# Attention with the probabilities as the stationary operand, and score items of 128x1536 in a ring of two

## The chip, the cores and the metric

The kernel is one program that runs on the 8 NeuronCores of one Trainium2 chip, one launch for the whole block. Each core has TensorE (PE, the matrix engine; its weight loads are listed apart as PEld), VectorE (DVE), ScalarE (ACT), GpSimd (POOL), SyncE (SP, which here only issues transfers) and 16 DMA engines. The on-chip memory SBUF and the accumulator memory PSUM both have 128 partitions; PSUM holds 8 banks of 512 float32 numbers a partition. The metric is the device time of the slowest core, in microseconds (us). The cores don't talk to each other: core c works on batch c // 4 and owns a quarter of its 8192 tokens (2048 tokens), but makes the keys and values of the whole sequence itself.

## What is computed

A hybrid encoder block: latent attention (MLA) and bidirectional retention in parallel, merged with gates, then a SwiGLU feed-forward. The attention part, which the change touches:

```python
def mla_attention(...):          # 8 heads, 8192 keys, 96 = 64 + 32 (rotary) dims for q and k, 64 for v
    ...
    def attend(q_blk):
        s = jnp.einsum('bhqd,bhkd->bhqk', q_blk, k) * scale
        p = jax.nn.softmax(s, axis=-1)
        return jnp.einsum('bhqk,bhkv->bhqv', p, v)
    ...
# around it:
y_a = o_a.astype(x.dtype) @ w_mla_out
merged = gates[..., :D] * y_a + gates[..., D:] * y_b      # y_b: retention
x = x + merged.astype(x.dtype) @ w_out
x = x + (jax.nn.silu(gate) * up) @ w_down                 # gate, up from rms_norm(x) @ w_gate_up
```

Since queries and keys are normalised, the softmax needs no maximum: the kernel takes exp of the scores, multiplies by the values, and divides by the sum of the exponentials at the end.

## The kernel before

The program has stages, each written out by hand for every engine, with semaphores between the engines. Stage 1 (to about 615 us) reads all tokens and makes the latent `ckvn` (128 x 8192, bf16), the turned queries (`OA` for even heads, `QTodd` for odd ones, 96 x 2048 each) and retention states. Stage 3 is the attention (615 to 1625 us). Stage 2 (after it, in spite of its number) is the retention over the core's own tokens, then come the merge and the feed-forward.

**The attention** loops over 8 heads, 4 query blocks of 512 queries each and 64 key tiles of 128 keys: 2048 steps. A query block of one head is a unit (32 of them). The kernel works in items of two steps, 1024 items `n`:

- `("s", n)`, line 962: two matmuls of 512 columns give the scores with keys on the partitions and the 512 queries along the columns, 128x1024 float32, two PSUM banks.
- exp, line 985: one ACT instruction turns them into probabilities `pt` (128x1024 bf16, three buffers).
- `("p", n)`, line 974: two matmuls of 512 columns with `Vp` (128 keys x 128: 64 value columns beside 64 columns of ones) as the stationary operand and `pt` as the moving one. They add up in one bank over the 64 key tiles of a unit; two banks (6 and 7) take turns by unit. The output has the value dims on 64 partitions and the sum of the exponentials, 64 times, on the other 64.
- at the end of a unit DVE takes the reciprocal of the sums (line 1025, 64x512) and multiplies (line 1027), which writes the output turned as the next stage wants it, into `OA`, over the queries of that block that are no longer wanted.

**Keys and values are made during the attention.** `("k", h, s)`, line 946: two matmuls give 1024 columns of a head's keys, DVE adds the rotary part (line 997, with factors `rkb` that SP's queue broadcasts from DRAM, line 914) and scales the rest out of PSUM (line 999). `("v", p, s)`, line 953: eight matmuls of 128 columns give the values of two heads for 8 key tiles, and DVE copies them in two instructions (lines 1006, 1007).

**The order** is one list, `order3`, that all engines walk through. Head 0's keys and values are made among its own first items, those of head h+1 during head h. Items s, k and v share **one ring of three places** of two banks each (`pair3`, banks 0 to 5): whoever comes next takes the next place, and PE waits until the work that had it three slots ago has been read. The scores run two items ahead of the probabilities: PE's row is s(n+2), p(n), s(n+3), p(n+1), and so on. DVE also makes `h_own` (normalised own tokens, line 1012) for stage 2 in 32 pieces. GpSimd's transfers of stage 2's weights wait for scores of certain items.

The semaphore `exp` counts finished exps, `pv` finished p items, `o` finished units, `kh` and `vh` finished keys and values.

## Time and profile before

| | before |
|---|---|
| median of the runs shown | 2674.1 us (2 runs, 2670.5 to 2677.7) |
| the profiled execution's own time | 2670.7 us |
| its span, slowest core (core 1) | 2669.1 us (cores 2654.2 to 2669.1) |
| PE / PEld / DVE / ACT / POOL busy | 89% / 40% / 42% / 56% / 13% |
| mean granted TensorE clock of the cores | 0.954 to 0.960 |
| attention, first exp to last PV matmul | 628.3 to 1624.9 us |

The span runs from the first to the last instruction of the core; the measured time is 1.6 us longer. Busy times are unions of intervals. A matmul's end is modelled, so that matmuls that follow each other closely overlap in the records: their pace is read from the starts, not from their lengths. An idle time is followed by what ended it.

### The profile page before, as it was taken

How to read it: one execution, taken by the hardware profiler on the slowest of the kernel's cores; microseconds unless marked ns; L12 is line 12 of the kernel's file. 1: busy time of each engine (PE TensorE's matmuls, PEld its weight loads, DVE VectorE, ACT ScalarE, POOL GpSimd, SP SyncE). 2: the span in 40 equal slices, each digit the busy share in tenths (PEclk: the TensorE clock that was granted, in tenths of full speed). 3: DMA queues.
4: the chain of work that ended last, by engine and by line, in shares of the span. 5: the costliest groups of instructions: out<-in, count | busy, mean ns of one | idle time of the engine just before them, and what ended most of it. 6: DMA issues, size and time to landing. Idle time of an engine off the chain costs nothing.

```text
span 2669.1 us, 36770 instructions; the slowest of 8 cores (2654.2 to 2669.1 us)
## 1 busy us (share of the span) xinstructions
PE 2367.8 (89%) x11834; PEld 1060.1 (40%) x11834; DVE 1120.8 (42%) x1703; ACT 1494.1 (56%) x2189; POOL 352.3 (13%) x428
## 2 busy tenths in 40 slices
PE   1466889887999999999999999988799879999998
PEld 0133444442434433433343333444444334444443
DVE  1655666657423332443333223466433342232323
ACT  1664455445999999999999995455411132101010
POOL 0142200010000000000000003567500001010110
PEclk9668999997999999999999999999899999999999
DMA  7532334312101110111111201000321333253535
GB/s 181 165 105 70 106 133 145 131 64 76 58 22 42 31 48 23 45 32 36 34 34 48 40 16 32 17 1 15 65 45 28 48 95 32 28 47 32 49 34 144
DMA packets 126328, 160.11 MB, mean 60 GB/s; under 512 B 76592, under 2 KB 79168, under 8 KB 125248
## 3 DMA queue, kind: packets, MB, share of 16 engines
q1 hardware_dynamic: 52864, 120.74, 14.2%
q0 software_dynamic: 73280, 37.03, 11.4%
q8 instruction: 102, 1.67, 0.3%
q14 instruction: 82, 0.67, 0.1%
HBM read 185.58 MB, written 8.66 MB: 73 GB/s over the span
## 4 chain that ended last, share of the span: by engine, by line
PE 69%; DVE 10%; ACT 7%; issue 5%; POOL 5%; DMA 3%; SPq 0%; DVEq 0%; ACTq 0%; POOLq 0%
PE psum L82 37%; PE psum L974 14%; PE psum L962 13%; ACT pt L985 4%; DVE rec L1025 2%; POOL gS L1130 1%; DMA posi<-posT 1%; PE psum L946 1%; POOL rr L1176 1%; DMA xs<-xT 1%; POOL OBt L1181 1%; DMA yT<-f 1%; PE psum L528 1%; POOL Qr L1137 1%; DVE y L1436 1%
## 5 line engine op out<-in xcount | busy, mean ns | idle before, releaser
L985 ACT ACTIVATE pt<-psum 128x1024 bf16<-128x1024 f32 x1024 | 951.9, 1135 | 57.5 <-PE psum L962 49.0
L974 PE MATMUL psum<-pt,Vp 128*128 128x512 bf16 x2048 | 615.0, 381 | 0.6 <-ACT pt L985 0.6
L962 PE MATMUL psum<-OA,Kh 96*128 96x512 bf16 x1024 | 309.6, 383 | 14.2 <-DVE Kh L999 10.8
L962 PE MATMUL psum<-QTodd,Kh 96*128 96x512 bf16 x1024 | 306.9, 380 | 5.8 <-DVE Kh L999 5.4
L974 PEld LDWEIGHTS psum<-pt,Vp 128*128 128x128 bf16 x2048 | 165.9, 97 | 298.8 <-issue 203.7
L1695 ACT ACTIVATE f<-psum 128x512 f32<-128x512 f32 x88 | 52.5, 597 | 350.9 <-PE psum L82 350.9
L1025 DVE RECIPROCAL rec<-psum 64x512 f32<-64x512 f32 x32 | 107.4, 3355 | 271.1 <-PE psum L974 270.9
L999 DVE SCALAR_TENSOR_TENSOR Kh<-psum,gg,rkb 64x1024 bf16<-64x1024 f32 x64 | 81.7, 1276 | 311.5 <-PE psum L946 311.0
L82 PE MATMUL psum<-x1n,wgu 128*128 128x512 bf16 x960 | 209.8, 381 | 0.0
L82 PE MATMUL psum<-wvall,xgb 128*128 128x512 bf16 x768 | 174.9, 381 | 0.0
L1708 DVE TENSOR_TENSOR actT<-psum,f 128x512 bf16<-128x512 f32 x88 | 60.9, 692 | 238.1 <-PE psum L82 238.1
L962 PEld LDWEIGHTS psum<-OA,Kh 96*128 96x128 bf16 x1024 | 99.1, 98 | 143.1 <-issue 38.1
L663 ACT CAST vt<-psum 128x512 bf16<-128x512 f32 x96 | 51.7, 589 | 182.7 <-PE psum L528 174.5
L82 PE MATMUL psum<-actT,wdn 128*128 128x512 bf16 x704 | 152.4, 379 | 0.0
L962 PEld LDWEIGHTS psum<-QTodd,Kh 96*128 96x128 bf16 x1024 | 98.9, 97 | 131.8 <-issue 23.6
L82 PE MATMUL psum<-wc,xgb 128*128 128x160 bf16 (+1 forms) x512 | 77.3, 305 | 75.7 <-DVE xgb L692 75.7
L82 PEld LDWEIGHTS psum<-x1n,wgu 128*128 128x128 bf16 x960 | 94.3, 98 | 114.2 <-issue 1.9
L1552 ACT ACTIVATE f<-psum 128x512 f32<-128x512 f32 x64 | 38.1, 597 | 152.0 <-PE psum L82 152.0
L1116 POOL DMA_DIRECT2D wv<-wvall x1 | 0.6, 604 | 884.2 <-PE psum L962 884.2
L82 PE MATMUL psum<-h_own,w 128*128 128x512 bf16 x512 | 116.7, 381 | 0.0
L82 PEld LDWEIGHTS psum<-wvall,xgb 128*128 128x128 bf16 x768 | 75.7, 99 | 93.1 <-issue 4.6
L82 PE MATMUL psum<-wkall,xgb 128*128 128x512 bf16 x384 | 103.6, 418 | 0.0
(242 smaller groups left out, 2994.3 us busy)
## 6 DMA issues: line engine op xcount, KB each, us to landing
xs<-xT SPq DMA_DIRECT2D x192, 256.0 KB, 4.0
xr<-xR SPq DMA_DIRECT2D x64, 512.0 KB, 4.3
rkb<-rkd SPq DMA_DIRECT2D x64, 384.0 KB, 3.5
yT<-f SPq DMA_DIRECT2D x32, 256.0 KB, 3.5
wgu<-wgu POOLq DMA_DIRECT2D x30, 256.0 KB, 6.5
w<-w POOLq DMA_DIRECT2D x8, 512.0 KB, 8.5
wgu_c<-wgu POOLq DMA_DIRECT2D x14, 256.0 KB, 6.8
wdn<-wdown POOLq DMA_DIRECT2D x16, 224.0 KB, 6.2
```

The source lines that it names most:

```text
L82: last = pe.e.matmul(out, lhsT=l, rhs=r, start=(i == 0), stop=(i == n - 1))
L528: m = pe.e.matmul(TT[:, p * 256:(p + 1) * 256], lhsT=kro[t % 2][:, 2 * p:2 * p + 2, :].rearrange("p h c -> p (h c)"), rhs=vt1[t % 2][:, p ...
L663: a.copy(out=vt1[i % 2][:, half * 512:(half + 1) * 512], in_=rb("V", i, half)).then_inc(*C.inc("vcopy", 2 * i + half))
L946: m = pe.e.matmul(pair3(e)[0:64, i * 512:(i + 1) * 512], lhsT=wkvbk[:, h * 64:(h + 1) * 64], rhs=ckvn[:, s * 1024 + i * 512:s * 1024 + (i ...
L962: m = pe.e.matmul(pair3(e)[:, i * 512:(i + 1) * 512], lhsT=Kh2[h % 2][:, kt * 128:(kt + 1) * 128], rhs=QT(h)[0:96, qb * TB:(qb + 1) * TB], ...
L974: m = pe.e.matmul(po3(u), lhsT=Vp[:, kt, (h % 2) * 64:(h % 2) * 64 + 128], rhs=pt3[n % 3][:, i * 512:(i + 1) * 512], start=(kt == 0), stop ...
L985: a.activation(out=pt3[n % 3][:], in_=pair3(("s", n))[:], func=AF.Exp).then_inc(*C.inc("exp", n))
L999: v.scalar_tensor_tensor(out=kh[0:64, cs], in0=pair3(e)[0:64, :], scalar=gg[:, 0:1], in1=rkb[mk % 2][0:64, :], op0=ALU.mult, op1=ALU.mult) ...
L1025: v.reciprocal(out=rec3[o, :], in_=po3(u)[d, :]).then_inc(*C.inc("rec", u))
L1552: a.activation(out=F4[2 * (n % 2) + i][:], in_=bank4("g%d" % i, n), func=AF.Sigmoid).then_inc(*C.inc("gate", (n, i)))
L1695: act.e.activation(out=F5[u % 3][:], in_=bank5(n), func=AF.Silu).then_inc(*C.inc("silu", (f0, i)))
L1708: v.tensor_tensor(out=actT[:, ci, b * TB:(b + 1) * TB], in0=bank5(n + 1), in1=F5[u % 3][:], op=ALU.mult).then_inc(*C.inc("act", (f0, i)))
```

## The change

Attention only; the arithmetic on each number stays, and the operand roles of the second matmul are swapped.

- **Items of three steps.** An item is now 128x1536 (three banks), 683 of them (the last has two steps); they run on across the borders of query blocks and heads, so that a unit (64 steps) can end inside an item. Two places of three banks (banks 0 to 5) take turns (`triple3`). s(m) waits for exp(m-2). The exp is one instruction of 1536 columns.
- **Probabilities stationary.** In p(m), each step becomes four matmuls: 128 queries of `pt` (128 keys x 128 queries) are loaded as weights, and 65 columns move (64 value columns and one of ones, `Vp[:, kt, h % 2, 0:65]`). The output has queries on the partitions: four groups of 128 columns in bank 6 (`PO3`), of which 65 are used. There is **one** such bank, so the first matmul of a unit waits until DVE has taken the unit before (`o`).
- **The end of a unit** on DVE: a reciprocal of 128x4 and one multiplication 128x256 into `OT` (queries on partitions, two heads side by side). A `t` work then turns 128x512 back into `OA`: four matmuls with the identity (`turned_heads`) and a DVE copy (`heads_back`), 16 times. The last (`LAST3`) stands in stage 2, behind its second K2 group.
- **Keys and values** are made in halves: 512 columns of keys (16 per head), 4 key tiles of values (16 per pair of heads, one DVE copy each), in a bank of their own (bank 7, `WORK3`), which t works use too. Each k, v or t waits until DVE has read the one before it. In head 0 they stand between s and p; later ones (`later3`) stand behind p, at other places than before.
- The weight transfers of stage 2 wait for the scores of the items that answer to those of before.

```diff
-    ps4 = [stack.enter_context(nc.psum_tensor("psum%d" % i, [128, 1024], F32)) for i in range(4)]
+    psum = stack.enter_context(nc.psum_tensor("psum", [128, 4096], F32))
+    ps4 = [psum[:, i * 1024:(i + 1) * 1024] for i in range(4)]
...
-    rec3 = sb("rec", [128, TB], F32)
+    rec3 = sb("rec", [128, 2, 4], F32)
+    mem.top = AFTER + 2 * 1024
     Kh2 = [sb("Kh%d" % i, [96, NT], BF16) for i in range(2)]
-    Vp = sb("Vp", [128, 64, 192], BF16)
-    pt3 = [sb("pt%d" % i, [128, 1024], BF16) for i in range(3)]
+    VW = 66
+    Vp = sb("Vp", [128, 64, 2, VW], BF16)
+    OT = sb("OT", [128, 16, 128], BF16)
+    pt3 = [sb("pt%d" % i, [128, 1536], BF16) for i in range(3)]
...
-        order3.append(("p", n_))
+        if h_ < 7 and 33 <= i_ < 97 and i_ % 4 == 1:
+            later3.append((2 * n_ + 1, ("k", h_ + 1, (i_ - 33) // 4)))
+        if h_ % 2 == 1 and h_ < 7 and i_ >= 97 and i_ % 2 == 1:
+            later3.append((2 * n_ + 1, ("v", h_ // 2 + 1, (i_ - 97) // 2)))
+        if h_ % 2 == 1 and i_ % 32 == 8 and i_ > 32:
+            later3.append((2 * n_ + 1, ("t", h_ // 2, i_ // 32 - 1)))
+        if h_ % 2 == 0 and h_ and i_ == 8:
+            later3.append((2 * n_ + 1, ("t", h_ // 2 - 1, 3)))
         if n_ >= 20 and n_ % 30 == 20 and n_ < 980:
-            order3.append(("h", n_ // 30 // 8, n_ // 30 % 8))
+            later3.append((2 * n_ + 1, ("h", n_ // 30 // 8, n_ // 30 % 8)))
+    order3 = [("k", 0, 0), ("s", 0), ("k", 0, 1), ("s", 1), ("v", 0, 0), ("k", 0, 2)]
+    ks_, vs_, at_ = 3, 1, 0
+    for m_ in range(NI3):
+        if m_ + 2 < NI3:
+            order3.append(("s", m_ + 2))
+        while vs_ < 16 and 4 * vs_ <= 3 * m_ + 5:
+            order3.append(("v", 0, vs_))
+            vs_ += 1
+        while ks_ < 16 and 4 * ks_ <= 3 * m_ + 14:
+            order3.append(("k", 0, ks_))
+            ks_ += 1
+        order3.append(("p", m_))
+        while at_ < len(later3) and later3[at_][0] <= 3 * m_ + 2:
+            order3.append(later3[at_][1])
+            at_ += 1
+    LAST3 = ("t", 3, 3)
+    order3.append(LAST3)
+    work3 = [e for e in order3 if e[0] in ("k", "v", "t")]
+    place3 = {e: r for r, e in enumerate(work3)}
+    PO3, WORK3 = bank(6), bank(7)
+    def triple3(m):
+        return psum[:, (m % 2) * 1536:(m % 2) * 1536 + 1536]
...
-            if e[0] == "k":
+            if e[0] == "k" and e[2] % 2 == 0:
...
-                    sp.wait_ge("kh", mk - 2)
-                sp.wait_ge("rkd", s // 2)
-                row = (s // 2) * 128 + h * 16 + (s % 2) * 8
+                    sp.wait_ge("kh", 2 * (mk - 2) + 1)
+                sp.wait_ge("rkd", s // 4)
+                row = (s // 4) * 128 + h * 16 + (s // 2 % 2) * 8
...
+    def turned_heads(pe, e):
+        _, p, qb = e
+        pe.wait_ge(*taken3(work3[place3[e] - 1]))
+        pe.wait_ge("o", (2 * p + 1) * 4 + qb)
+        for j in range(4):
+            m = pe.e.matmul(WORK3[:, j * 128:(j + 1) * 128], lhsT=OT[:, 4 * qb + j, :], rhs=ident[:], start=True, stop=True)
+        m.then_inc(*C.inc("t_ps", p * 4 + qb))
...
+        for e in order3[:-1]:
+            if place3.get(e, 0) > 0:
+                pe.wait_ge(*taken3(work3[place3[e] - 1]))
...
-                for i in range(2):
-                    m = pe.e.matmul(pair3(e)[0:64, i * 512:(i + 1) * 512], lhsT=wkvbk[:, h * 64:(h + 1) * 64],
-                                    rhs=ckvn[:, s * 1024 + i * 512:s * 1024 + (i + 1) * 512], start=True, stop=True)
-                m.then_inc(*C.inc("k_ps", h * 8 + s))
+                pe.e.matmul(WORK3[0:64, :], lhsT=wkvbk[:, h * 64:(h + 1) * 64], rhs=ckvn[:, s * 512:(s + 1) * 512],
+                            start=True, stop=True).then_inc(*C.inc("k_ps", h * 16 + s))
...
+            elif e[0] == "t":
+                turned_heads(pe, e)
...
+                m = e[1]
+                if m >= 2:
+                    pe.wait_ge("exp", m - 2)
+                for i, st in enumerate(steps3(m)):
+                    h, qb, kt = st // 256, st // 64 % 4, st % 64
+                    pe.wait_ge("kh", h * 16 + kt // 4)
+                    q = pe.e.matmul(triple3(m)[:, i * 512:(i + 1) * 512], lhsT=Kh2[h % 2][:, kt * 128:(kt + 1) * 128],
                                     rhs=QT(h)[0:96, qb * TB:(qb + 1) * TB], start=True, stop=True)
-                m.then_inc(*C.inc("scores", n))
+                q.then_inc(*C.inc("scores", m))
...
-                if kp == 0 and u >= 2:
-                    pe.wait_ge("o", u - 2)
-                for i in range(2):
-                    kt = kp * 2 + i
-                    m = pe.e.matmul(po3(u), lhsT=Vp[:, kt, (h % 2) * 64:(h % 2) * 64 + 128], rhs=pt3[n % 3][:, i * 512:(i + 1) * 512],
-                                    start=(kt == 0), stop=(kt == 63))
-                m.then_inc(*C.inc("pv", n))
+                m = e[1]
+                pe.wait_ge("exp", m)
+                    pe.wait_ge("vh", (h // 2) * 16 + kt // 4)
+                    if kt == 0 and u >= 1:
+                        pe.wait_ge("o", u - 1)
+                    for j in range(4):
+                        q = pe.e.matmul(PO3[:, j * 128:j * 128 + 65], lhsT=pt3[m % 3][:, i * 512 + j * 128:i * 512 + (j + 1) * 128],
+                                        rhs=Vp[:, kt, h % 2, 0:65], start=(kt == 0 and j == 0), stop=(kt == 63), skip_group_check=True)
+                    if kt == 63:
+                        q.then_inc(*C.inc("unit", u))
+                        q = None
+                if q is not None:
+                    q.then_inc(*C.inc("pv", m))
...
-        for n in range(1024):
-            act.wait_ge("scores", n)
-            if n >= 3:
-                act.wait_ge("pv", n - 3)
-            a.activation(out=pt3[n % 3][:], in_=pair3(("s", n))[:], func=AF.Exp).then_inc(*C.inc("exp", n))
+        for m in range(NI3):
+            act.wait_ge("scores", m)
+            if m >= 3:
+                act.wait_ge("pv" if (3 * m - 6) % 64 else "unit", m - 3 if (3 * m - 6) % 64 else (3 * m - 6) // 64 - 1)
+            w = 512 * len(steps3(m))
+            a.activation(out=pt3[m % 3][:, 0:w], in_=triple3(m)[:, 0:w], func=AF.Exp).then_inc(*C.inc("exp", m))
...
+        v.memset(Vp[:, :, :, 64:66], 1.0).then_inc(*C.inc("vones", "all"))
...
+                v.tensor_tensor(out=kh[64:96, cs], in0=KRS[64:96, cs], in1=rkb[mk % 2][64:96, rs], op=ALU.mult)
+                dve.wait_ge("k_ps", h * 16 + s)
+                v.scalar_tensor_tensor(out=kh[0:64, cs], in0=WORK3[0:64, :], scalar=gg[:, 0:1], in1=rkb[mk % 2][0:64, rs],
+                                       op0=ALU.mult, op1=ALU.mult).then_inc(*C.inc("kh", h * 16 + s))
...
-                v.tensor_copy(out=Vp[:, s * 8:(s + 1) * 8, 0:64], in_=ps[:, :, 0:64])
-                v.tensor_copy(out=Vp[:, s * 8:(s + 1) * 8, 128:192], in_=ps[:, :, 64:128]).then_inc(*C.inc("vh", p * 8 + s))
+                dve.wait_ge("v_ps", p * 16 + s)
+                v.tensor_copy(out=Vp[:, s * 4:(s + 1) * 4, :, 0:64], in_=WORK3.rearrange("p (j a c) -> p j a c", j=4, a=2)).then_inc(
+                    *C.inc("vh", p * 16 + s))
+            elif e[0] == "t":
+                heads_back(dve, e)
...
-                v.reciprocal(out=rec3[o, :], in_=po3(u)[d, :]).then_inc(*C.inc("rec", u))
+            elif e[0] == "p" and any(st % 64 == 63 for st in steps3(e[1])):
...
+                po = PO3.rearrange("p (j c) -> p j c", j=4)
+                dve.wait_ge("unit", u)
+                if u >= 2:
+                    dve.wait_ge("o", u - 2)
+                v.reciprocal(out=rec3[:, u % 2, :], in_=po[:, :, 64]).then_inc(*C.inc("rec", u))
                 dve.wait_ge("rec", u)
-                v.tensor_tensor(out=OA[o, h // 2, qs], in0=po3(u)[o, :], in1=rec3[o, :], op=ALU.mult).then_inc(*C.inc("o", u))
+                if h >= 2:
+                    dve.wait_ge("t_ps", (h // 2 - 1) * 4 + qb)
+                v.tensor_tensor(out=OT[:, 4 * qb:4 * qb + 4, (h % 2) * 64:(h % 2) * 64 + 64], in0=po[:, :, 0:64],
+                                in1=rec3[:, u % 2, :].unsqueeze(2).broadcast_to([128, 4, 64]), op=ALU.mult).then_inc(*C.inc("o", u))
...
-        pool.wait_ge("scores", 895)
+        pool.wait_ge("scores", 597)
...
+            if i == 1:
+                turned_heads(pe, LAST3)
```

**PE where the attention starts.** `L946`/`L967` are key matmuls (k), `L953`/`L973` value matmuls (v), `L962`/`L985` scores (s), `L974`/`L997` probabilities times values (p); `xN` counts matmuls in a row. Before:

```order
L946 MATMUL psum<-ckvn_83,wkvbk_85 64x512 x2
L953 MATMUL psum<-wkvbv_86,ckvn_83 128x128 x8
L946 MATMUL psum<-ckvn_83,wkvbk_85 64x512 x2
L953 MATMUL psum<-wkvbv_86,ckvn_83 128x128 x8
L962 MATMUL psum<-OA_81,Kh_108_150 128x512 x6
L946 MATMUL psum<-ckvn_83,wkvbk_85 64x512 x2
L974 MATMUL psum<-pt_111_153,Vp_152 128x512 x2
```

and now:

```order
L967 MATMUL psum<-ckvn_83,wkvbk_85 64x512
L985 MATMUL psum<-OA_81,Kh_108_150 128x512 x3
L967 MATMUL psum<-ckvn_83,wkvbk_85 64x512
L985 MATMUL psum<-OA_81,Kh_108_150 128x512 x3
L973 MATMUL psum<-wkvbv_86,ckvn_83 128x128 x4
L967 MATMUL psum<-ckvn_83,wkvbk_85 64x512
L985 MATMUL psum<-OA_81,Kh_108_150 128x512 x3
L973 MATMUL psum<-wkvbv_86,ckvn_83 128x128 x4
L967 MATMUL psum<-ckvn_83,wkvbk_85 64x512
L997 MATMUL psum<-Vp_152,pt_112_154 128x65 x12
```

The first scores now stand behind one key work of half the size; in head 0 a value and a key work can stand together between s and p (9 of the first 17 items have both), and a p is 12 matmuls of 65 columns for three steps.

**PE at the end of the attention.** `L82` is the first matmul group of stage 2 (keys of the own tokens, K2; 8 matmuls a group), `L957` the turning of `LAST3`. Before:

```order
L974 MATMUL psum<-pt_112_154,Vp_152 128x512 x2
L974 MATMUL psum<-pt_113_155,Vp_152 128x512 x2
L974 MATMUL psum<-pt_111_153,Vp_152 128x512 x2
L82 MATMUL psum<-wk_135_177,h_own_158 128x512 x48
L82 MATMUL psum<-wv_129_171,h_own_158 128x512 x16
```

and now:

```order
L985 MATMUL psum<-QTodd_82,Kh_109_151 128x512 x2
L997 MATMUL psum<-Vp_152,pt_114_156 128x65 x12
L997 MATMUL psum<-Vp_152,pt_112_154 128x65 x12
L997 MATMUL psum<-Vp_152,pt_113_155 128x65 x8
L82 MATMUL psum<-wk_136_178,h_own_159 128x512 x16
L957 MATMUL psum<-ident_45,OT_153 128x128 x4
L82 MATMUL psum<-wk_136_178,h_own_159 128x512 x32
```

The turning of the last unit stands behind two of stage 2's groups.

**DVE at the same place.** `L1025`/`L1058` is the reciprocal of a unit, `L1027`/`L1062` the multiplication, `L1018` the copy of turned heads into `OA`, `L1370`/`L1408` the first instruction of stage 2's key products. Before:

```order
L1025 RECIPROCAL rec_149<-psum 64x512
L1027 TENSOR_TENSOR OA_81<-psum,rec_149 64x512
L1370 TENSOR_TENSOR ka_131_173<-psum,cs_87 128x512
```

and now:

```order
L1058 RECIPROCAL rec_149<-psum 128x4
L1062 TENSOR_TENSOR OT_153<-psum,rec_149 128x4x64
L1018 CAST OA_81<-psum 128x512
L1058 RECIPROCAL rec_149<-psum 128x4
L1062 TENSOR_TENSOR OT_153<-psum,rec_149 128x4x64
L1018 CAST OA_81<-psum 128x512
L1408 TENSOR_TENSOR ka_132_174<-psum,cs_87 128x512
```

Stage 2's key products now stand behind the copy of the last turned heads, which itself needs PE's `L957` behind two K2 groups.

## Rows read from the trace of the kernel before

**Rows 1.** The page: its head, and busy time of each engine.

```profile
span 2669.1 us, 36770 instructions; the slowest of 8 cores (2654.2 to 2669.1 us)
PE 2367.8 (89%) x11834; PEld 1060.1 (40%) x11834; DVE 1120.8 (42%) x1703; ACT 1494.1 (56%) x2189; POOL 352.3 (13%) x428
```

**Rows 2.** Busy us of each engine by stretch: PE, PEld, DVE, ACT, POOL, clock.

```profile
1000.00:1100.00 100.00, 99.87 (x444) 38.52 (x442) 31.52 (x24) 99.22 (x109) 0.00 (x0) 1.00 0.14 42
```

**Rows 3.** Timeline of ACT: start, us, line, shapes, count; releaser of idle time.

```profile
637.71 1.94 ACT L985 ACTIVATE pt<-psum 128x1024 bf16<-128x1024 f32 x2 [0.29 <-PE psum L962]
...
1486.60 137.60 ACT L985 ACTIVATE pt<-psum 128x1024 bf16<-128x1024 f32 x150 [0.18 <-PE psum L962]
...
1622.92 1.28 ACT L985 ACTIVATE pt<-psum 128x1024 bf16<-128x1024 f32 x1
```

**Rows 4.** Timeline of one item in the steady state, PE and PEld.

```profile
1000.22 0.13 PEld L974 LDWEIGHTS psum<-pt,Vp 128*128 128x128 bf16 x2 [0.36 <-issue]
1000.25 0.59 PE L974 MATMUL psum<-pt,Vp 128*128 128x512 bf16 x2
1000.68 0.60 PE L962 MATMUL psum<-OA,Kh 96*128 96x512 bf16 x2
1001.16 0.59 PE L974 MATMUL psum<-pt,Vp 128*128 128x512 bf16 x2
```

**Rows 5.** Groups by line and form: ACT from PSUM, at two widths.

```profile
L1552 ACT ACTIVATE f<-psum 128x512 f32<-128x512 f32 x64 | 38.1, 597 | 152.0 <-PE psum L82 152.0
L1353 ACT ACTIVATE Sst<-psum 128x1024 bf16<-128x1024 f32 x16 | 16.4, 1024 | 30.4 <-PE psum L1282 30.4
```

**Rows 6.** Timeline: short matmuls that each load their own weights, clock at full.

```profile
654.80 0.46 PEld L953 LDWEIGHTS psum<-wkvbv,ckvn 128*128 128x128 bf16 x8 [0.43 <-issue]
654.83 0.61 PE L953 MATMUL psum<-wkvbv,ckvn 128*128 128x128 bf16 x8
```

**Rows 7.** Timeline: the start of the attention.

```profile
623.36 1.22 DVE L997 TENSOR_TENSOR Kh<-KRS,rkb 32x1024 bf16<-32x1024 bf16 x1 [2.64 <-DMA rkb<-rkd]
...
628.32 1.28 DVE L999 SCALAR_TENSOR_TENSOR Kh<-psum,gg,rkb 64x1024 bf16<-64x1024 f32 x1
...
629.74 1.01 PE L962 MATMUL psum<-OA,Kh 96*128 96x512 bf16 x2 [1.53 <-DVE Kh L999]
...
630.85 1.02 ACT L985 ACTIVATE pt<-psum 128x1024 bf16<-128x1024 f32 x1 [1.51 <-PE psum L962]
```

**Rows 8.** Groups by line and form: DVE.

```profile
L1025 DVE RECIPROCAL rec<-psum 64x512 f32<-64x512 f32 x32 | 107.4, 3355 | 271.1 <-PE psum L974 270.9
L735 DVE TENSOR_TENSOR rs<-rstd_tm 128x4 f32<-128x4 f32 x12 | 2.4, 203 | 8.2 <-ACT rstd_tm L590 8.2
L800 DVE TENSOR_TENSOR qn<-psum,qs 128x256 bf16<-128x256 f32 x32 | 13.4, 420 | 16.2 <-ACT qs L579 16.2
L1006 DVE CAST Vp<-psum 128x512 bf16<-128x512 f32 x32 | 22.1, 691 | 63.1 <-PE psum L953 63.1
```

**Rows 9.** Timeline: the end of the attention and the start of stage 2.

```profile
1624.35 0.59 PE L974 MATMUL psum<-pt,Vp 128*128 128x512 bf16 x2 [0.33 <-ACT pt L985]
1624.78 3.62 PE L82 MATMUL psum<-wk,h_own 128*128 128x512 bf16 x16
...
1625.12 3.35 DVE L1025 RECIPROCAL rec<-psum 64x512 f32<-64x512 f32 x1 [25.18 <-PE psum L974]
1628.57 0.69 DVE L1027 TENSOR_TENSOR OA<-psum,rec 64x512 bf16<-64x512 f32 x1
1629.30 0.69 DVE L1370 TENSOR_TENSOR ka<-psum,cs 128x512 f32<-128x512 f32 x1
...
1630.80 7.18 PE L82 MATMUL psum<-wk,h_own 128*128 128x512 bf16 x32 [2.40 <-DVE kb L1373]
```

**Rows 10.** Busy us of PE by stretch and granted clock: before the attention, its start, stage 2.

```profile
150.00:175.00 25.00, 14.83 (x69) 0.64 0.35 111
...
1760.00:1780.00 20.00, 15.71 (x137) 1.00 0.00 1
```

More of the change, by code:

```diff
@@ L894, in build_nc @@
-    slots3 = [e for e in order3 if e[0] in ("k", "v", "s")]
-    slot3 = {e: r for r, e in enumerate(slots3)}
-    def pair3(e):
-        return ps4[slot3[e] % 3]
-    def po3(u):
-        return bank(6 + u % 2)
+        if h_ < 7 and 33 <= i_ < 97 and i_ % 4 == 1:
[4 more added lines that the diff above has]
+            later3.append((2 * n_ + 1, ("t", h_ // 2, i_ // 32 - 1)))
@@ L903, in sp_p3, with steps3, taken3 @@
+    LAST3 = ("t", 3, 3)
[5 more added lines that the diff above has]
+        return psum[:, (m % 2) * 1536:(m % 2) * 1536 + 1536]
+    def steps3(m):
+        return range(3 * m, min(3 * m + 3, STEPS))
+    def taken3(e):
+        return {"k": ("kh", e[1] * 16 + e[2]), "v": ("vh", e[1] * 16 + e[2]), "t": ("oa", e[1] * 4 + e[2])}[e[0]]
     def sp_p3(sp):
@@ L949, in pe_p3 @@
             elif e[0] == "v":
                 _, p, s = e
-                for j in range(8):
-                    kt = s * 8 + j
-                    m = pe.e.matmul(pair3(e)[:, j * 128:(j + 1) * 128], lhsT=ckvn[:, kt * 128:(kt + 1) * 128],
+                for j in range(4):
+                    kt = s * 4 + j
+                    m = pe.e.matmul(WORK3[:, j * 128:(j + 1) * 128], lhsT=ckvn[:, kt * 128:(kt + 1) * 128],
                                     rhs=wkvbv[:, p * 128:(p + 1) * 128], start=True, stop=True)
-                m.then_inc(*C.inc("v_ps", p * 8 + s))
+                m.then_inc(*C.inc("v_ps", p * 16 + s))
+            elif e[0] == "t":
+                turned_heads(pe, e)
@@ L1336, in output @@
             a.copy(out=OBt[:, 15 - i, :, :], in_=heads2(pair2("O", i))).then_inc(*C.inc("ob", i))
-        act.wait_ge("exp", 1023)
-        act.wait_ge("scores", 1023)
+        act.wait_ge("exp", NI3 - 1)
+        act.wait_ge("scores", NI3 - 1)
         snap("f", 0, 0)
```

75 lines of the change are left out of this document (19 added, 56 removed).

## The prediction

> **What bounds the kernel now.** First the page [rows 1]: the span is 2669.1 us and PE is busy 89% of it, ACT 56%. That average says little of the stage that changes, so next come the busy times by stretch: in 100 us of attention ACT is busy 99.22 us and PE 99.87 us at full clock [rows 2]. PE's share deceives, since a matmul's record overlaps the next one's. The starts tell it: p to p is 0.91 us (1000.25 to 1001.16), but from p to s is 0.43 us (1000.25 to 1000.68), so four matmuls of 512 columns take 0.216 us each, 0.865 us of 0.915, and PE then waits [rows 4]. ACT is the bound: of 150 exps the first starts at 1486.60 and the last at 1622.92, 136.32 us for 149, **0.915 us each**, with no idle record between [rows 3].
>
> The stage loses time beside that. Item 5 starts at 637.71, and the last exp ends at 1624.20 [rows 3]: 986.5 us for 1019 items, where 1019 x 0.915 = 932.3. So 54 us go to places where ACT starves: key and value works take a place of the ring of three from the scores.
>
> **1. A wider exp.** ACT's records from PSUM are 597 ns for 512 columns and 1024 ns for 1024 [rows 5]: 427 ns for 512 more. So 1536 columns should take 0.915 + 0.427 = **1.342 us** for three steps, against 1.372 if nothing of an instruction's time were fixed. Those are the two bounds; I take 1.342, as both widths are measured. Items 3 to the end are 2039 steps, 679.7 items: 912 us (upper bound 932.5).
>
> **2. The second matmul in pieces.** A step was one 512-column matmul with one load (0.216 us), now it is four loads and four matmuls of 65 columns. No such matmul is in the trace. Below, a piece costs its columns: 0.216 x 65/512 = 0.027 us. Above, eight value matmuls of 128 columns, each with its own load, take 0.61 us, of which the last one's record is 0.22 (0.054 for its columns and 0.16 beyond them, point 3): 7 intervals in 0.39, 0.056 us each [rows 6]. A piece with half the columns and the same load can't be slower than that. Between them: two loads of 128x128 stand within 0.13 us, and one alone is recorded with 0.097, so the second starts 0.033 us after the first, with a matmul started between them [rows 4]. I take **0.035 us**, the value nearest to the same engine and the same load. An item then is 3 x 0.216 + 12 x 0.035 = 1.07 us of PE in 1.342 us of ACT; at 0.056 it is 1.32 us, just under ACT.
>
> *Weighed against it:* the Trainium skill, TensorE: Matmul & The Clock Gate, section Back-to-back issue gap, states about 81 ns a matmul for a sustained stream of load and matmul pairs at 128 columns. The row above shows 56 ns for such pairs, so the measurement decides. By the page, an item would take an estimated 0.65 + 12 x 0.081 = 1.62 us of PE and the kernel some 190 us more than before.
>
> **3. The signals.** From rows: exp's end to PE 0.15 us (1624.20 to 1624.35), PE to DVE 0.18 (1624.94 to 1625.12), DVE to DVE 0.10 (1628.47 to 1628.57), DVE to PE 0.14 (629.60 to 629.74), PE to ACT 0.10 (630.75 to 630.85) [rows 3, 7, 9]. A matmul's record outlasts its columns by 0.16 us (0.377 against 0.216; two in 0.59 [rows 4]).
> Let T be the end of exp(m). s(m+2) runs from T+0.15 to T+0.80 and is ready for ACT at T+1.06; ACT wants it at T+1.34. p(m) ends at T+1.22, before exp(m+1) frees PE for s(m+3) at T+1.49. The two-place ring is deep enough, with 0.28 us to spare. A later k, v or t work (0.22 us, behind p) fits into the gap; it no longer takes a place from the scores, so the 54 us of starving goes, and the next points are what comes instead.
>
> **4. The one output bank.** At a unit's end the next unit's first piece waits for DVE: last piece 0.19 us, signal 0.18, a reciprocal of 128x4 (0.20, by the 203 ns of a DVE operation on 128x4), 0.10, the multiplication of 128x256 out of PSUM (0.42), 0.14 [rows 8, 9]: 1.23 us, 1.2 beyond the piece's own. Queued behind the waiting piece on PE are the rest of p(m) and s(m+3), and ACT waits for that. s(m+3) starts at T+0.15+0.65+0.42+1.2 = T+2.42, is ready at T+3.33, and is wanted at T+2.68: 0.64 us late. A unit ends at step 63 + 64u, so in the last place of an item one time in three; there the wait is covered by the next scores. Of 31 units 21 pay: **13.4 us**.
>
> **5. Head 0 and collisions.** In head 0, nine items have a v and a k between s and p, and the k waits until DVE has copied v. PE's item is then 0.65 (s) + 0.22 (v) + 0.17 + 0.18 + 0.69 (DVE copy) + 0.14 + 0.22 (k) + 0.42 (p) = 2.69 us for 1.34. The first such item after a free one makes ACT 1.06 us late, one straight after it 1.35. Item 0 is in the start below; m = 1 and 16 stand alone, three pairs follow: 2 x 1.06 + 3 x 2.41 = **9.3 us**. Later a t meets a k or v with no scores between them four times, each with such a copy before s: about 0.97 us late, **3.9 us**.
>
> **6. The start.** The key factors land at 623.36 as before. Half of 1.22 and half of 1.28 us on DVE [rows 7] and 0.14 give s(0) at 624.75, its exp at 626.3. Then, at the low clock of the start (about 0.43 us a matmul), k, s, v, k follow each other through DVE: s(1) 627.6, s(2) 632.0, v and k to 635.3, p(0), s(3) 636.0, and exp(3), which holds steps 9 to 11, at **637.3**. Before, step 10 began at 637.71 [rows 3]: the same pace, nothing won or lost.
>
> **7. The end.** The reciprocal of 3.35 us and the multiplication held stage 2's key products until 1629.30, 4.52 us after the last p was issued (1624.78) [rows 9]. Now DVE waits there for the turning of the last heads behind two K2 groups: 16 x 0.216 = 3.45, 0.22 + 0.17 for four 128-column matmuls, 0.18, 0.73 for the copy (as for the multiplication there): 4.75 us. So 0.2 us lost. I cost the shorter reciprocals elsewhere at nothing: ACT's exps hide them. The moved transfers of stage 2's weights wait for the same steps as before.
>
> **The sum.** 637.3 + 912.1 + 13.4 + 9.3 + 3.9 = 1576.0 for the end of the last exp, before 1624.2: 48.2 less, 0.2 back. The span becomes 2669.1 - 48.0 = 2621.1. The profiled execution took 2670.7 us for that span, so 2622.7; its time lies 3.4 us under the median of the runs shown, so the median would be 2626. I take **2624 us**, 1.9% under 2674.1. About 2% is what a measurement of this kernel can tell from no change: 2620.6 is that border.
>
> **The rivals.**
> *A, PE becomes the bound.* Pieces at the upper bound of 0.056 us: 680 x 1.32 = 898, the k, v and t works after head 0's first 20 items (112 x 0.216 + 64 x 0.224 = 38.5), 21 x 1.2 at the units, 13 for head 0 and collisions: 974. The last exp ends at 1611, 13 less than before: about **2660**. For it: no record shows a piece faster than 0.056. Against: that pace is just 128 columns' time.
> *B, the single banks cost more.* If all 31 unit ends paid 1.2 us and the 176 later works 0.22 each, 76 us stood where I have 17: 2624 + 59 = **2683**. Half of that gives 2654. Against: 0.27 us of PE's item are free.
> *C, slower: a load isn't hidden.* With 65 columns (0.027 us) there is little to hide a load behind. If load and matmul followed each other (0.033 + 0.027 = 0.060), the sum is 680 x 1.37 + 76 = 1008, **2694**; with the whole recorded load of 0.097 unhidden and the matmul under it, 680 x 1.81 + 76 = 1307, **2994**. The sum equals before at 0.058 us a piece and is over 2% slower from 0.064. For it: a record of 0.097. Against: 128-column pairs at 0.056 hide it wholly.
> *D, slower: the clock.* PE's work drops from 0.865 in 0.915 to 1.07 in 1.342 us (80%). At 14.83 busy us in 25 the granted clock was 0.64, but at 15.71 in 20 it was full [rows 10]. At the lower level, 1.2 GHz, everything on PE takes twice as long, 2.1 us an item (2 x 1.07): some **3200**.
>
> **Chances.** My forecast (own range 2612 to 2636) 0.66, of which 0.33 lie under the border; better than 2612: 0.03; A 0.14; B 0.08; C 0.06 (0.02 of it within 2%); D 0.03. Faster 0.36; within 2% 0.33 + 0.14 + 0.08 + 0.02 = 0.57; slower 0.07. The range from 2608 to 2658 holds my forecast and the nearer halves of A and B, about 0.8.
>
> **What the profile would show.** ACT: 683 exps with starts 1.34 us apart in clean runs (1: right), their sum near 916 us. PE: 12 pieces of a p in about 0.42 us; 0.67 is rival A, 0.72 or more C. ACT idle after PE 0.64 us at 21 unit ends, DVE's multiplication 0.42 us. Rows of the first 25 us with DVE copies between v and k. The stage's first exp near 626.3, last end near 1576. Granted clock full from 640 on. Wrong it would be if ACT's pace stayed at 0.457 us a step, or if PE had no gap before s.

## The result, and the profile after

| | before | after |
|---|---|---|
| median | 2673.0 us (6 runs) | 2635.1 us (6 of 9 runs) |
| ratio | | 0.986 [0.985, 0.988] |
| span of the slowest core; of the cores | 2669.1; 2654.2 to 2669.1 us | 2632.8; 2623.5 to 2632.8 us |
| PE / PEld / DVE / ACT / POOL busy | 89 / 40 / 42 / 56 / 13% | 85 / 45 / 40 / 56 / 13% |
| first exp's start to the last exp's | 987.6 to 994.6 us | 961.5 to 964.6 us |

38 us less, 1.4%: within the 2% called no change. The forecast was 50 us less (2624), and the time lies in the range of 2608 to 2658. In some executions the cores of one die or of both show a lower granted clock and take longer; all medians here leave these out (over all nine runs after, the median is 2636.3 us), but the intervals of split, early and both in the next section still hold one such run each. The page after, its head and the groups that answer to [rows 1, 8]:

```profile
span 2632.8 us, 48190 instructions; the slowest of 8 cores (2623.5 to 2632.8 us)
PE 2243.0 (85%) x18042; PEld 1188.5 (45%) x18042; DVE 1044.8 (40%) x1847; ACT 1465.2 (56%) x1848; POOL 352.5 (13%) x428
...
L1013 ACT ACTIVATE pt<-psum 128x1536 bf16<-128x1536 f32 (+1 forms) x683 | 923.7, 1502 | 53.5 <-PE psum L985 49.8
...
L1058 DVE RECIPROCAL rec<-psum 128x4 f32<-128x4 f32 x32 | 5.8, 182 | 346.9 <-PE psum L997 346.9
```

Busy time by stretch in the steady state, with the columns of [rows 2]. PE's and ACT's gaps are now seen in the records:

```profile
1000.00:1100.00 100.00, 89.47 (x1119) 53.87 (x1116) 29.99 (x47) 97.29 (x73) 0.00 (x0) 1.00 0.15 46
```

One item there on PE (timeline), against [rows 4]:

```profile
1000.38 0.81 PE L985 MATMUL psum<-OA,Kh 96*128 96x512 bf16 x3 [0.17 <-ACT pt L1013]
1000.81 0.62 PEld L997 LDWEIGHTS psum<-Vp,pt 128*128 128x128 bf16 x12
1001.02 0.53 PE L997 MATMUL psum<-Vp,pt 128*128 128x65 bf16 x12
...
1001.72 0.81 PE L985 MATMUL psum<-OA,Kh 96*128 96x512 bf16 x3 [0.17 <-ACT pt L1013]
```

From s to s is 1.34 us, ACT's pace. Twelve pieces stand in 0.53 us, of which the last one's record is 0.19: 11 intervals in 0.34, **0.031 us a piece**. PE's item is so 0.64 + 12 x 0.031 = 1.01 us, and PE waits for ACT before each s.

The timeline of ACT, against [rows 3]. The records of single exps take 1.45 to 1.58 us and outlast the pace by 0.11 to 0.24, so an idle of 0.62 is 0.73 to 0.86 us lost; what a place costs is therefore read from starts:

```profile
627.25 1.45 ACT L1013 ACTIVATE pt<-psum 128x1536 bf16<-128x1536 f32 x1 [11.35 <-PE psum L985]
...
637.47 1.45 ACT L1013 ACTIVATE pt<-psum 128x1536 bf16<-128x1536 f32 x1 [2.64 <-PE psum L985]
...
660.42 1.45 ACT L1013 ACTIVATE pt<-psum 128x1536 bf16<-128x1536 f32 x1 [2.51 <-PE psum L985]
...
684.08 28.68 ACT L1013 ACTIVATE pt<-psum 128x1536 bf16<-128x1536 f32 x21 [0.55 <-PE psum L985]
713.42 57.98 ACT L1013 ACTIVATE pt<-psum 128x1536 bf16<-128x1536 f32 x43 [0.66 <-PE psum L985]
772.02 28.32 ACT L1013 ACTIVATE pt<-psum 128x1536 bf16<-128x1536 f32 x21 [0.62 <-PE psum L985]
...
869.50 20.25 ACT L1013 ACTIVATE pt<-psum 128x1536 bf16<-128x1536 f32 x15 [1.63 <-PE psum L997]
890.60 57.87 ACT L1013 ACTIVATE pt<-psum 128x1536 bf16<-128x1536 f32 x43 [0.85 <-PE psum L985]
...
1567.72 25.35 ACT L1013 ACTIVATE pt<-psum 128x1536 bf16<-128x1536 f32 x19 [0.62 <-PE psum L985]
```

**The books of the stage.** The rows alternate between 21 and 43 items: two unit ends of three leave an idle, the third hides. From exp(3) at 637.47 to exp(24) at 684.08 stand 46.6 us for 21 items, 28.2 at 1.342: 18.4 lost, 0.7 of it at the first unit end. From 684.08 to the last exp's end at 1593.07 stand 909.0 us for 1976 steps, 883.9 at pace, so 25 lost (0.3 of these is the last record's tail). Read from the starts of single exps, 18.5 of them go at the 20 paying unit ends that are left, 5.9 in four collisions of t with k or v (1.75, 1.58, 1.23, 1.30), and only 0.2 at the ten hidden ends.

| | predicted | measured |
|---|---|---|
| exp(3) starts | 637.3 | 637.5 |
| unit ends | 13.4 (21 x 0.64; 10 x 0) | 19.2 (21 x 0.91; 10 x 0.02) |
| head 0 | 9.3 | 17.7 |
| collisions | 3.9 | 5.9 |
| elsewhere | 0 | 0.5 |
| last exp ends | 1576.0 | 1593.1 |

Together these terms were 16.7 us too small, which is the distance of the last exp's end but for some tenths. Against the kernel before, the first 72 steps took 13.6 us more (56.8 us from the first exp to exp(24), before 43.2 to exp(36)), and the rest 43.6 us less (from there to the last exp's start 907.8, before 951.4). What follows the attention went the other way: from the last exp's start to the span's end the cores took 1039.5 to 1049.1 us before (six of eight 1044.8 to 1049.1) and 1039.4 to 1042.7 after.

### The profile page after: what moved, and what is told of

Same layout as the page of the kernel before. It is cut to its first block, busy times and chain, and to the rows that moved or that the text cites. A ratio compares the mean times of both kernels' runs of the same rounds, so it can differ in the third digit from the quotient of the medians.

```text
span 2632.8 us, 48190 instructions; the slowest of 8 cores (2623.5 to 2632.8 us)
## 1 busy us (share of the span) xinstructions
PE 2243.0 (85%) x18042; PEld 1188.5 (45%) x18042; DVE 1044.8 (40%) x1847; ACT 1465.2 (56%) x1848; POOL 352.5 (13%) x428
## 4 chain that ended last, share of the span: by engine, by line
PE 47%; ACT 29%; issue 8%; DVE 7%; POOL 4%; DMA 4%; ACTq 0%; SPq 0%; DVEq 0%; POOLq 0%
PE psum L82 38%; ACT pt L1013 25%; PE psum L985 4%; PE psum L997 2%; POOL gS L1166 1%; DMA posi<-posT 1%; DMA yT<-f 1%; DMA xs<-xT 1%; POOL rr L1212 1%; POOL OBt L1217 1%; PE psum L529 1%; ACT sqk L627 1%; POOL Qr L1173 1%; DVE y L1474 1%; PE psum L558 1%
## 5 line engine op out<-in xcount | busy, mean ns | idle before, releaser
L1013 ACT ACTIVATE pt<-psum 128x1536 bf16<-128x1536 f32 (+1 forms) x683 | 923.7, 1502 | 53.5 <-PE psum L985 49.8
L997 PEld LDWEIGHTS psum<-Vp,pt 128*128 128x128 bf16 x8192 | 340.6, 97 | 189.7 <-issue 35.0
L997 PE MATMUL psum<-Vp,pt 128*128 128x65 bf16 x8192 | 364.9, 193 | 23.9 <-DVE OT L1062 22.9
L985 PE MATMUL psum<-OA,Kh 96*128 96x512 bf16 x1024 | 282.8, 384 | 42.6 <-ACT pt L1013 31.0
L985 PE MATMUL psum<-QTodd,Kh 96*128 96x512 bf16 x1024 | 276.8, 378 | 35.8 <-ACT pt L1013 32.9
L82 PE MATMUL psum<-x1n,wgu 128*128 128x512 bf16 x960 | 210.5, 381 | 0.0
L1033 DVE SCALAR_TENSOR_TENSOR Kh<-psum,gg,rkb 64x512 bf16<-64x512 f32 x128 | 95.1, 743 | 211.4 <-PE psum L967 210.5
L82 PE MATMUL psum<-wvall,xgb 128*128 128x512 bf16 x768 | 174.8, 381 | 0.0
L82 PE MATMUL psum<-actT,wdn 128*128 128x512 bf16 x704 | 152.4, 379 | 0.0
L82 PEld LDWEIGHTS psum<-x1n,wgu 128*128 128x128 bf16 x960 | 94.4, 98 | 114.8 <-issue 2.9
L1058 DVE RECIPROCAL rec<-psum 128x4 f32<-128x4 f32 x32 | 5.8, 182 | 346.9 <-PE psum L997 346.9
L82 PE MATMUL psum<-wc,xgb 128*128 128x160 bf16 (+1 forms) x512 | 75.7, 301 | 77.4 <-DVE xgb L693 77.4
L985 PEld LDWEIGHTS psum<-OA,Kh 96*128 96x128 bf16 x1024 | 76.4, 97 | 123.4 <-issue 82.5
L985 PEld LDWEIGHTS psum<-QTodd,Kh 96*128 96x128 bf16 x1024 | 76.1, 96 | 111.8 <-issue 67.2
L82 PEld LDWEIGHTS psum<-wvall,xgb 128*128 128x128 bf16 x768 | 75.8, 99 | 92.9 <-issue 4.1
L82 PE MATMUL psum<-h_own,w 128*128 128x512 bf16 x512 | 115.9, 379 | 0.0
L82 PEld LDWEIGHTS psum<-actT,wdn 128*128 128x128 bf16 x704 | 68.9, 98 | 83.1
```

The costliest lines, as they stand in the source:

```text
L82: last = pe.e.matmul(out, lhsT=l, rhs=r, start=(i == 0), stop=(i == n - 1))
L985: q = pe.e.matmul(triple3(m)[:, i * 512:(i + 1) * 512], lhsT=Kh2[h % 2][:, kt * 128:(kt + 1) * 128], rhs=QT(h)[0:96, qb * TB:(qb + 1) * TB ...
L997: q = pe.e.matmul(PO3[:, j * 128:j * 128 + 65], lhsT=pt3[m % 3][:, i * 512 + j * 128:i * 512 + (j + 1) * 128], rhs=Vp[:, kt, h % 2, 0:65], ...
L1013: a.activation(out=pt3[m % 3][:, 0:w], in_=triple3(m)[:, 0:w], func=AF.Exp).then_inc(*C.inc("exp", m))
L1033: v.scalar_tensor_tensor(out=kh[0:64, cs], in0=WORK3[0:64, :], scalar=gg[:, 0:1], in1=rkb[mk % 2][0:64, rs], op0=ALU.mult, op1=ALU.mult).t ...
```

## The experiments

The theory: ACT sets the pace of an item, a piece is far from PE's limit, and the loss is the two-place ring at unit ends (the rest of p and s(m+3) queue behind the piece that waits for DVE) and head 0's chain through the one work bank. The rivals: width brings little and the pieces all; PE is near its bound. The kernel before took 2672.1 us beside the first four, 2674.4 beside the others. "Attention" is the time from the first exp's start to the last's (before 987.6 to 994.6, after 961.5 to 964.6).

| run | median, us | ratio to before | attention, us |
|---|---|---|---|
| items2 | 2632.4 | 0.985 [0.983, 0.987] | 958.0 to 958.8 |
| wide128 | 2701.7 | 1.011 [1.009, 1.013] | 1029.3 |
| split | 2623.5 | 0.981 [0.979, 0.984] | 947.2 to 950.2 |
| early | 2624.5 | 0.986 [0.978, 0.994] | 950.0 to 950.5 |
| both | 2608.5 | 0.980 [0.974, 0.987] | 935.6 to 936.0 |
| items2early | 2625.6 | 0.982 [0.980, 0.984] | 954.2 to 954.6 |
| kbehind | 2632.1 | 0.985 [0.983, 0.987] | 960.9 to 962.1 |
| best | 2599.8 | 0.972 [0.970, 0.974] | 930.8 to 931.3 |

Only best is clearly more than 2% under before; both is 2.5% under by its median, which its interval leaves open. Gaps of 2 or 3 us between two of these times are not told apart.

**items2: the pieces alone, with the old width.** Items of two steps in a ring of three places, all else as after.

```diff
-        return psum[:, (m % 2) * 1536:(m % 2) * 1536 + 1536]
+        return psum[:, (m % 3) * 1024:(m % 3) * 1024 + 1024]
...
-                if m >= 2:
-                    pe.wait_ge("exp", m - 2)
+                if m >= 3:
+                    pe.wait_ge("exp", m - 3)
```

> The changed kernel with items of two steps (128x1024) in a ring of three places; all else as changed. Theory (the wider exp saves its fixed part): exp starts 0.915 us apart instead of 1.342 for three steps, 0.457 us a step instead of 0.447, so 2040 steps cost 21 us more. Unit ends then always fall on an item's border with the next scores between, and the ring is three deep, so the 21 losses of 0.76 us at unit ends (16 us) mostly go. In sum 2641 to 2655 us, about 5 to 18 over the changed kernel's 2636. Rival (the width is worth nothing, the gain is the works' own bank alone): the pace stays at 0.447 us a step and the time falls to about 2620.

It took 2632.4, 2.7 us *less* than the changed kernel, which their intervals don't tell apart. Neither number was met. The timeline of ACT:

```profile
863.27 235.54 ACT L1013 ACTIVATE pt<-psum 128x1024 bf16<-128x1024 f32 x256 [0.66 <-PE psum L985]
1099.12 235.54 ACT L1013 ACTIVATE pt<-psum 128x1024 bf16<-128x1024 f32 x256 [0.30 <-PE psum L985]
```

256 exps, eight unit ends, and between the rows 0.30 us of idle. The wait at a unit end is there on PE, but hardly reaches ACT, which has the scores of one item more ahead:

```profile
1000.28 0.42 DVE L1062 TENSOR_TENSOR OT<-psum,rec 128x256 bf16<-128x256 f32 x1
...
1000.85 0.40 PE L997 MATMUL psum<-Vp,pt 128*128 128x65 bf16 x8 [0.60 <-DVE OT L1062]
```

A head (256 steps) takes 117.9 us here (half of 863.27 to 1099.12) and, by the books above, 909.0/1976 x 256 = 117.8 in the changed kernel. Behind the first 72 steps the two need the same, 908.3 and 907.8 us: all that the wider exp saves is spent at its unit ends and collisions. The 3 to 6 us by which the attention is shorter here lie in head 0. So the change's gain against before comes from the rest of it: pieces, banks of their own and the short unit end. No run tells these three apart.

The trace of before shows one place where they act together. Behind a unit's 3.35 us reciprocal, DVE comes late to the scaling of a key work, and PE waits for the ring's place that this work holds. Then the granted clock fell on the profiled core (core 1) and not on core 6, at the same place of the program (`--windows`, PE alone):

```profile
857.10 0.59 PE L962 MATMUL psum<-QTodd,Kh 96*128 96x512 bf16 x2 [1.80 <-DVE Kh L999]
```

```profile
857.00:862.00 5.00, 4.90 (x21) 0.66 0.00 0
```

```profile
857.00:862.00 5.00, 3.78 (x23) 1.00 0.00 0
```

The five cores of before with six such falls in the attention took 994.5 to 994.6 us for it, the one with four 991.2, the two with two 987.9 and 987.6: some 1.7 us a fall. In the changed kernel no core has one behind head 0, so some 10 of the 43.6 us that the profiled core gained there are clock.

**wide128: what if a piece were at its upper bound?** Each piece moves 128 columns instead of 65; the 63 more are not read. The columns always start at the even head's, so odd heads get the even head's values and the output is wrong; the work beside it is the same.

```diff
-                        q = pe.e.matmul(PO3[:, j * 128:j * 128 + 65], ...
-                                        rhs=Vp[:, kt, h % 2, 0:65], ...
+                        q = pe.e.matmul(PO3[:, j * 128:(j + 1) * 128], ...
+                                        rhs=Vp[:, kt, :, :].rearrange("p a c -> p (a c)")[:, 0:128], ...
```

> Each piece moves 128 columns instead of 65, with the same loads. The columns beyond the 65th are unused, and odd heads read the even head's values, so the output differs from the reference's; the work beside it is the same. Theory (pieces are bound by their columns, loads are hidden): 0.056 us a piece instead of 0.031, PE gets 1.32 us of work in an item of 1.34 and every key, value and turning work and every unit end pushes ACT back: 974 us for items 3 to the end against 956 measured, 15 to 30 us over the changed kernel. Rival (a load of 128 columns sets the pace, not the columns): the pace of a piece and the time stay, 2636 within 5 us.

2701.7 us, 67 over the changed kernel: far beyond the expectation (15 to 30), and beyond rival A's 2660. The piece itself was as A had it, 0.055 us: (0.83 - 0.22) / 11.

```profile
1001.12 0.81 PE L985 MATMUL psum<-OA,Kh 96*128 96x512 bf16 x3
...
1001.77 0.83 PE L997 MATMUL psum<-Vp,pt 128*128 128x128 bf16 x12
...
1002.45 0.81 PE L985 MATMUL psum<-OA,Kh 96*128 96x512 bf16 x3
```

Items without extra work take 1.31 to 1.33 us, PE's own pace. An item with a k work took 1.76 instead of A's 1.32 + 0.22 = 1.54 (719.38 to 721.14):

```profile
719.38 0.83 PE L997 MATMUL psum<-Vp,pt 128*128 128x128 bf16 x12
...
720.14 0.40 PE L967 MATMUL psum<-ckvn,wkvbk 128*64 128x512 bf16 x1
...
720.48 0.82 PE L985 MATMUL psum<-OA,Kh 96*128 96x512 bf16 x3
...
721.14 0.83 PE L997 MATMUL psum<-Vp,pt 128*128 128x128 bf16 x12
```

From p to s with the k between is 1.10 us, against 0.68 without (1001.77 to 1002.45). So a k costs 0.42 where PE is the bound, and after each delay there is no slack to catch up with. A's mechanism was priced too low: from 2701.7 us down to before's 2672.1 at 680 x 12 pieces is 0.0036 us a piece, so an estimated 0.052 was the break-even, not 0.058. The distance between 0.031 and 0.055 decided the sign.

**split: unit ends off the path.** Where a unit ends inside an item, the next unit's pieces are issued behind the next scores (`rest3`).

```diff
+                cut = [i for i, st in own if st % 64 == 0 and i > 0]
+                if cut:
+                    pieces3(pe, m, own[:cut[0]])
+                    rest3 = (m, own[cut[0]:])
...
                 q.then_inc(*C.inc("scores", m))
+                if rest3 is not None:
+                    pieces3(pe, *rest3)
```

> Where a unit ends inside an item, the pieces of the next unit stand behind the next item's scores instead of ahead of them (21 places); nothing else changes. Theory (the wait for the one output bank makes the scores late, 0.76 us each): the idle time of ACT at these places goes, 14 to 17 us less, about 2620 us. Rival (the scores are late anyway, since exp frees their place late, or the loss moves into the next item): within 4 us of the changed kernel.

The attention is some 14 us shorter, and the forecast 14 to 17 and 2620 us are about met (2623.5). ACT's timeline (core 0) now has no row that ends at a unit end; 139 and 79 items run through, with some 0.2 us left at each end, and the idles that stay are the t collisions:

```profile
668.64 187.99 ACT L1026 ACTIVATE pt<-psum 128x1536 bf16<-128x1536 f32 x139 [1.30 <-PE psum L1001]
858.25 106.47 ACT L1026 ACTIVATE pt<-psum 128x1536 bf16<-128x1536 f32 x79 [1.61 <-PE psum L967]
```

**early: head 0's chain.** Its first eight value works run before the first keys, in two banks by turns, while ACT has nothing to do anyway; the later eight stand in items without a k, but for one.

```diff
-    order3 = [("k", 0, 0), ("s", 0), ("k", 0, 1), ("s", 1), ("v", 0, 0), ("k", 0, 2)]
-    ks_, vs_, at_ = 3, 1, 0
+    order3 = [("v", 0, s_) for s_ in range(8)] + [("k", 0, 0), ("s", 0), ("k", 0, 1), ("s", 1), ("k", 0, 2)]
+    ks_, vs_, at_ = 3, 8, 0
+    vat_ = {3: 8, 7: 9, 11: 10, 13: 11, 15: 12, 17: 13, 18: 14, 19: 15}
```

> The first eight value works of head 0 are made before the first keys, while DVE waits for the key factors to land (617 to 623 us), in turns in the work bank and in a bank of the ring that the scores need later; the other eight stand where no key work stands, but for one. Theory (head 0 is bound by the chain through the one work bank, 2.8 us for each value and key pair, and the granted clock falls because PE waits there): exp 24 starts 11 to 15 us earlier relative to the first exp, the clock stays at full from 645 on, 2622 to 2626 us. Rival (head 0 is bound by the transfers of the key factors, or by the low clock at the start whatever stands there): at most 4 us less.

The attention is 11.5 to 14.5 us shorter, the kernel 11. The first exp did not come later.

**both** has the two edits together.

> The early value works and the split unit ends together. Theory (the two losses lie at different places and add up): exps first to last 935 to 938 us (changed kernel 962 to 965, either one alone 950 and 947 to 950), 2607 to 2612 us. Rival (they share slack that only one can use): 2618 or more.

2608.5 us, and the attention 26 to 29 us shorter than after: the two gains add up, so they were separate losses.

```profile
637.15 17.11 ACT L1034 ACTIVATE pt<-psum 128x1536 bf16<-128x1536 f32 x12 [0.87 <-PE psum L1009]
...
664.97 185.28 ACT L1034 ACTIVATE pt<-psum 128x1536 bf16<-128x1536 f32 x137 [0.65 <-PE psum L1009]
```

**items2early** has items of two steps with the edit of early, so it is both's counterpart at the old width (its unit ends cost nothing to begin with).

> Two-step items in the ring of three, with head 0's first eight value works early: no unit end is late there, no head 0 chain. Against the kernel with both repairs this leaves the width alone. Theory (the fixed part of an exp is 0.06 us, 341 exps fewer save 21 us; the changed kernel got none of that because its unit ends and the shallower ring cost as much): about 14 to 21 us slower than both, near 2624. Rival (the width is worth nothing even without the waits): the same as both.

2625.6 against 2608.5, the attention 954.3 against 935.8. Of these 18.5 us, 4.4 lie in the first 72 steps (46.0 against 41.6), where the value works also stand at other places, so they are not the width's alone. Behind them stand 908.3 against 894.1: **with the waits at unit ends gone the wider exp is worth some 14 us**. At pace it is 2039 x (0.915/2 - 1.342/3) = 21; against its own pace both still loses 11.1 us there, half of it in the four collisions, and items2early 5.2.

**kbehind: is it the chain or PE's order?** Head 0's k stands behind p instead of ahead of it, so that no piece waits for the copy between v and k.

```diff
-        while ks_ < 16 and 4 * ks_ <= 3 * m_ + 14:
-            order3.append(("k", 0, ks_))
-            ks_ += 1
         order3.append(("p", m_))
+        while ks_ < 16 and 4 * ks_ <= 3 * m_ + 14:
+            order3.append(("k", 0, ks_))
+            ks_ += 1
```

> In head 0 the key works stand behind p instead of ahead of it; the chain through the one work bank (value matmuls, DVE copy, key matmul, DVE scaling, four signals, 2.8 us a pair) is as long as before. Theory (the chain is the bound, not what PE holds back behind it): exps first to last within 4 us of the changed kernel's 962 to 965. Rival (PE's order is the bound: p stands behind the waiting key work): 8 us or more less.

The attention is 0 to 4 us shorter, and most of this is clock: seven of its eight cores and five of the changed kernel's kept the full clock in head 0, and these took 960.9 to 961.4 and 961.5 to 961.7 us. The order on PE is a small part; the chain itself (matmul, DVE copy, matmul, DVE scaling, all through one bank) is the bound.

**best** adds two edits to both: t works move to items that hold no k or v, and DVE's last turned copy stands behind stage 2's second group of key products.

```diff
+        if e_[0] == "t":
+            while t_ // 3 in full3:
+                t_ += 3
...
+                if i == 1:
+                    heads_back(dve, LAST3)
```

> Both repairs, and two small ones: a t work never shares its gap with a k or v (4 places, 1.5 us each), and DVE copies the last turned heads behind stage 2's second key products instead of ahead of the first. Theory: 5 us less in the attention, 1 to 2 us less after it than both, 2601 to 2606 us. Rival (the places are hidden, the tail is bound by GpSimd's sums of keys): within 2 us of both.

2599.8 us: 35.3 less than the change and 2.8% under before. Of the 8.7 us against both, 4.7 lie in the attention, where the four collisions are gone:

```profile
666.46 291.77 ACT L1041 ACTIVATE pt<-psum 128x1536 bf16<-128x1536 f32 x216 [0.65 <-PE psum L1016]
958.50 326.93 ACT L1041 ACTIVATE pt<-psum 128x1536 bf16<-128x1536 f32 x242 [0.27 <-PE psum L980]
```

The stretch behind it is 5.0 us shorter on the slowest core (1038.9 against 1043.9), where 1 to 2 were expected, and the first exp came later by 1.2. ACT's first copy of stage 2 waits 10.13 us here and 14.18 in both. A part of this is clock (last section).

## Why the prediction was right, and where it missed

The time was 11 us over the forecast, at the upper edge of its own range (2612 to 2636). That it stayed inside is in part luck: the losses in the attention were 16.7 us more than forecast, and a shorter stretch behind it, which no step had (point 7), gave some 4 back.

1. **The wider exp: right.** 43 items in 57.98 us are 42 x 1.342 + 1.45 and 0.17; the sum of busy time is 923.7, above the "near 916" given, since idle times now keep records from overlapping.
2. **The pieces: right.** 0.031 us against 0.035 taken, from bounds of 0.027 and 0.056. The Trainium skill, TensorE: Matmul & The Clock Gate, section Back-to-back issue gap, has two figures: for a lone matmul N/2.4 + 2.5 ns, an estimated 30 ns at 65 columns and 56 at 128, and about 81 ns for sustained pairs at 128. This trace (31 ns, and wide128's 55) agrees with the first, though each matmul here has its own load.
3. **The one output bank: mechanism right, term too small.** The chain is as written. In the first case a step of it can be read:

```profile
681.63 0.29 PE L997 MATMUL psum<-Vp,pt 128*128 128x65 bf16 x4
682.02 0.18 DVE L1058 RECIPROCAL rec<-psum 128x4 f32<-128x4 f32 x1 [1.92 <-PE psum L997]
682.31 0.42 DVE L1062 TENSOR_TENSOR OT<-psum,rec 128x256 bf16<-128x256 f32 x1
...
682.88 0.40 PE L997 MATMUL psum<-Vp,pt 128*128 128x65 bf16 x8 [0.96 <-DVE OT L1062]
...
683.12 0.81 PE L985 MATMUL psum<-OA,Kh 96*128 96x512 bf16 x3
```

   From the last piece's start (681.63 + 3 x 0.031) to the next unit's first is 1.16 us, 1.23 predicted. The mis-sized term is what it costs ACT: by the starts a bare end is 0.78 to 0.97 us against 0.64, and up to 1.23 where a key or value work stands right behind the item. The step "there the wait is covered by the next scores" held, with 0.2 us at ten ends. In sum 19.2 us for 13.4. Split bears the mechanism out: it takes away some 14.
4. **Head 0: the chain right, its price half.** The pair of a v and a k took 2.80 us for the 2.69 predicted, but two things came on top. Recovery between them was less than assumed (ACT came 1.3 to 1.6 us late per item put at 1.06 or 1.35, and 0.6 and 0.8 in two that were to be free). And the step "granted clock full from 640 on" fell:

```profile
635.00:640.00 5.00, 4.05 (x34) 0.50 0.24 79
640.00:645.00 5.00, 5.00 (x40) 0.63 0.13 55
645.00:650.00 5.00, 3.11 (x39) 1.00 0.07 24
650.00:655.00 5.00, 4.06 (x45) 1.00 0.24 82
655.00:660.00 5.00, 4.06 (x36) 0.74 0.54 127
660.00:665.00 5.00, 5.00 (x40) 0.58 0.42 136
```

   (PE alone: its busy time, the granted clock, then DMA.) The clock stayed at its lower level, 1.2 GHz, until 643.7, fell to it again from 657 to 664, and matmuls of 512 columns took 0.43 us there. The four items in these stretches took about 4.9 us beyond what like items take at full clock. Before, the clock was full from 636 until the falls told of under items2. The second fall came on three of the eight cores alone (0, 2 and 5), and these took 964.4 to 964.6 us for the attention; the other five, with the same program, took 961.5 to 961.7 and lost 14.6 us in head 0 instead of 17.7. So this fall costs 3 us. Core 1, without it:

```profile
650.00:655.00 5.00, 4.06 (x51) 1.00 0.44 149
655.00:660.00 5.00, 4.02 (x46) 1.00 0.31 116
```

5. **Collisions: right in number, 1.47 us each for 0.97.** From t to s are 1.91 us (866.33 to 868.24), 0.29 more than the works and the copy add up to in the prediction (1.62), since the copy starts 0.46 us after t's record ends. Best bears out that t works are the cause.

```profile
866.33 0.39 PE L957 MATMUL psum<-ident,OT 128*128 128x128 bf16 x4
...
867.18 0.69 DVE L1018 CAST OA<-psum 128x512 bf16<-128x512 f32 x1 [1.01 <-PE psum L957]
...
868.02 0.38 PE L973 MATMUL psum<-wkvbv,ckvn 128*128 128x128 bf16 x4 [1.30 <-DVE OA L1018]
...
868.24 0.81 PE L985 MATMUL psum<-QTodd,Kh 96*128 96x512 bf16 x3
```

6. **Start and end: right.** exp(3) at 637.47 for 637.3, though the first exp came 0.95 later than given, within the spread by core (622.3 to 627.3). At the end the key products were released 4.55 us after the last p (1593.59 for PE, 1598.14 on DVE), 4.75 predicted, 4.52 before.
7. **What stood in no step:** the stretch behind the attention was some 4 us shorter than before, which made up a quarter of the miss. Items2's cores took 1040.0 to 1043.6, those of both 1042.8 to 1044.7. DVE's wait for transfers at the end of the kernel is 5.7 us shorter on the profiled core (20.8 for 26.5 us), but no run here isolates why, and that stays open. And of the 54 us of starving that the prediction puts down to the ring's places, some 10 came with the falls of the clock told of under items2: the term went as forecast, but not for that reason alone.

**The rivals.** A's condition didn't come (PE waits for ACT), and wide128 shows that its price was too low by some 40 us; half of that is that it put each of 112 key works at 0.22 us where one costs 0.42 on a bound PE. B in part: single banks cost 25 us (19.2 + 5.9) and not 17, far from its 76. C: no load was exposed, 0.031 us a piece. D came for some 6 us on the profiled core (4.9 and 1.4), not for the stage.
